# Transposing the normalised x by DMA instead of by TensorE in an encoder layer

### What does this kernel compute?

```python
def _rmsnorm(x, g):
    xf = x.astype(jnp.float32)
    var = jnp.mean(xf * xf, axis=-1, keepdims=True)
    return (xf * lax.rsqrt(var + RMS_EPS) * g.astype(jnp.float32)).astype(x.dtype)

def _layer(x, ...):
    xn = _rmsnorm(x, norm_mix)
    z = xn @ w_in                       # 1024 -> p, q, k, v (512 each), gates (2048)
    gates = jax.nn.sigmoid(g + b_gate)
    g_pool, g_na = gates[..., :D_MODEL], gates[..., D_MODEL:]
    pool_out = _multiscale_pool(p, w_pool_grp, pool_scale) @ w_pool_proj
    na_out = _neighbourhood_attention(q, k, v, rpb) @ w_na_proj
    x = x + (g_pool * pool_out + g_na * na_out) @ w_out
    xn = _rmsnorm(x, norm_mlp)
    hid = jnp.square(jax.nn.relu(xn @ w_ff1))
    return x + hid @ w_ff2              # then a final _rmsnorm
```

### What does the change do?

In the stages the transposes of `xs` are issued by SyncE as transposing DMA transfers from SBUF to SBUF; the six tiles before the first stage keep TensorE. The scheduler's keys of `xnT` and `xn2T` are split by tile of 128 tokens, and two issues are moved: those of the first pair of `xnT` ahead of the loads of the residual, and the last of `xn2T` ahead of the gather of V.

```diff
--- before.py
+++ after.py
@@ -31,6 +31,7 @@
         self.lastw = {}
         self.readers = {}
         self.dsems = {}
+        self.parts = {}
 
     def new_sem(self, name):
         self.nsem += 1
@@ -40,6 +41,8 @@
         return self.stack.enter_context(self.nc.sbuf_tensor(name, shape, dtype))
 
     def op(self, eng, fn, reads=(), writes=(), dsem=None):
+        reads = [p for k in reads for p in self.parts.get(k, (k,))]
+        writes = [p for k in writes for p in self.parts.get(k, (k,))]
         E = self.eng[eng]
         known = E["known"]
         waits = {}
@@ -173,6 +176,8 @@
 def build_nc(seq_lens):
     nc = bass.Bass("TRN2", target_bir_lowering=False, dynamic_dma_scratch_size=4096)
     P = Prog(nc)
+    P.parts = {"xnT%d" % u: ["xnT%d_%d" % (u, i) for i in range(2)] for u in range(4)}
+    P.parts["xn2T"] = ["xn2T_%d" % i for i in range(4)]
     NS_OF = [S // 512 for S in seq_lens]
     NS = sum(NS_OF)
     J = NS * 4
@@ -523,9 +528,13 @@
         sl = j % 2
         norm_prep(xa[:, sl, :], "xa%d" % sl, sl, g1b, "g1b", sl)
 
-    def a_tr(j):
+    def dma_tr(xsslot, dstT, dstkeys, tcol):
+        P.op("sp", lambda e: e.dma_start(out=dstT[:, :, tcol:tcol + 128], in_=xs[:, xsslot, :], transpose=True),
+             reads=["xs%d" % xsslot], writes=dstkeys, dsem="tr%d" % xsslot)
+
+    def a_tr(j, tr=dma_tr):
         us = (j // 2 + 1) % 4
-        norm_tr(j % 2, xnT, ["xnT%d" % us], us * 256 + (j % 2) * 128)
+        tr(j % 2, xnT, ["xnT%d_%d" % (us, j % 2)], us * 256 + (j % 2) * 128)
 
     def blk_keys(blk):
         return ["xnT%d" % ((2 * blk) % 4), "xnT%d" % ((2 * blk + 1) % 4)]
@@ -819,12 +828,12 @@
                 for jj in nxt[2:4]:
                     a_load(jj)
             if bi == 1:
+                for jj in nxt[0:2]:
+                    a_tr(jj)
                 x_res(s)
                 if s + 1 < NS:
                     nls = stage_of[s + 1][1]
                     tab_set(nls == 0, nls == NS_OF[stage_of[s + 1][0]] - 1)
-                for jj in nxt[0:2]:
-                    a_tr(jj)
                 for jj in nxt[2:3]:
                     a_norm(jj)
             if bi == 2:
@@ -839,7 +848,7 @@
             norm_prep(xr[:, tl, :], "xr%d" % tl, 2 + tl, g2b, "g2b", tl % 2)
 
         def n_tr(tl):
-            norm_tr(tl % 2, xn2T, ["xn2T"], tl * 128)
+            dma_tr(tl % 2, xn2T, ["xn2T_%d" % tl], tl * 128)
         if nxt:
             pslot, pkey = ws_acquire(BP)
             p_part(wk8(pslot), pkey, nxt[0:2])
@@ -879,9 +888,9 @@
         if nxt:
             p_part(wk8(pslot), pkey, nxt[2:4])
             ws_release(pslot)
+        n_tr(3)
         if s + 2 <= NS:
             v_gather(s + 2)
-        n_tr(3)
         if s + 1 < NS:
             q_proj(s + 1)
             pooling(s + 1)
@@ -1005,9 +1014,9 @@
     p_norm(0)
     p_norm(1)
     ws_fill(1)
-    a_tr(0)
+    a_tr(0, norm_tr)
     p_norm(2)
-    a_tr(1)
+    a_tr(1, norm_tr)
     p_norm(3)
     cast(gsc[:, 0:1536].bitcast(BF16), c_mask.rearrange("p k v q -> p (k v q)"), "masks")
     ws_fill(1)
@@ -1016,17 +1025,17 @@
     load(bgT[:], b_gate, "bgT")
 
     def rest():
-        a_tr(2)
+        a_tr(2, norm_tr)
         p_norm(4)
-        a_tr(3)
+        a_tr(3, norm_tr)
         p_norm(5)
         cast(amat[:], c_amat, "amat")
         P.op("dve", lambda e: e.memset(qbd[:].rearrange("p a b c d -> p (a b c d)"), 0.0),
              writes=["qbd%d_%d" % (c, hh) for c in range(4) for hh in range(2)])
         ws_fill(1)
         P.op("pool", lambda e: e.dma_start(out=wgn, in_=w_grp.rearrange("g c d -> c g d"), max_dma_last_dim=8192), writes=WGN, dsem="wgn")
-        a_tr(4)
-        a_tr(5)
+        a_tr(4, norm_tr)
+        a_tr(5, norm_tr)
     k_back([0, 1], rest)
     P.op("dve", lambda e: e.memset(vst[:, :, :, 64:65], 1.0), writes=VST)
     v_back([[0, 1], [2, 3, 4, 5]])
```

### Where does the old version spend its time?

How to read it: one execution, slowest core, us unless ns; L and a number is a source line. 1 busy time by engine, 2 the same in 40 slices (tenths; PEclk the granted TensorE clock), 3 DMA queues, 4 the chain that set the end, 5 groups by cost and what they waited for, 6 DMA issues and landing times.

```text
span 4457.4 us, 66999 instructions; the slowest of 8 cores (4439.8 to 4457.4 us)
## 1 busy us (share of the span) xinstructions
PE 4257.8 (96%) x23902; PEld 2115.2 (47%) x24348; DVE 1969.8 (44%) x2973; ACT 1425.3 (32%) x2170; POOL 306.9 (7%) x546
## 2 busy tenths in 40 slices
PE   3789999999999999999999999999999999999999
PEld 1344444444545454545454544445444444454544
DVE  2534444444444444444444354544445443444443
ACT  1323333233333333333333332333333332333321
POOL 1011110000000000010101010000000000000000
PEclk8799999999999999999999999999999999999999
DMA  9898887845454545454545454545554454545443
GB/s 160 228 192 190 172 206 180 230 166 192 159 182 166 181 161 185 163 187 160 191 152 193 152 190 157 193 164 186 176 181 182 178 185 170 197 157 182 166 161 123
DMA packets 208046, 790.71 MB, mean 177 GB/s; under 512 B 23080, under 2 KB 105000, under 8 KB 138216
## 3 DMA queue, kind: packets, MB, share of 16 engines
q1 hardware_dynamic: 143176, 698.81, 44.6%
q0 software_dynamic: 60512, 58.23, 9.6%
q10 hardware_dynamic: 4032, 29.36, 1.7%
HBM read 755.50 MB, written 89.07 MB: 189 GB/s over the span
## 4 chain that ended last, share of the span: by engine, by line
PE 89%; DMA 5%; SPq 2%; issue 1%; DVE 1%; ACT 1%; POOL 0%; DVEq 0%; ACTq 0%; POOLq 0%
PE psum L939 24%; PE psum L912 24%; PE psum L782 11%; PE psum L855 6%; PE psum L802 6%; PE psum L620 3%; PE psum L572 3%; PE psum L547 3%; PE psum L704 2%; PE psum L604 2%; PE psum L643 2%; DMA wring<-w_ff 2%; PE psum L505 1%; SPq L352 1%; DMA vtok<-vd 1%
## 5 line engine op out<-in xcount | busy, mean ns | idle before, releaser
L939 PE MATMUL psum<-wring,arena 128*128 128x512 bf16 x5000 | 1154.1, 380 | 20.0 <-DMA wring<-w_ff 13.6
L912 PE MATMUL psum<-xn2T,wring 128*128 128x512 bf16 x4963 | 1140.8, 381 | 9.6 <-DVE xn2T L478 1.4
L939 PEld LDWEIGHTS psum<-wring,arena 128*128 128x128 bf16 x5120 | 491.1, 98 | 554.2 <-issue 21.6
L912 PEld LDWEIGHTS psum<-xn2T,wring 128*128 128x128 bf16 x5120 | 492.0, 98 | 542.1 <-issue 10.7
L919 DVE TENSOR_TENSOR arena<-rl 128x512 bf16<-128x512 f32 x640 | 443.2, 693 | 606.1 <-ACT rl L917 604.6
L917 ACT ACTIVATE rl<-psum 128x512 f32<-128x512 f32 x640 | 382.2, 597 | 743.4 <-PE psum L912 606.4
L782 PE MATMUL psum<-xnT,wring 128*128 128x512 bf16 x2520 | 602.0, 380 | 2.3 <-issue 0.2
L625 ACT ACTIVATE pTs<-psum 128x1024 bf16<-128x1024 f32 x320 | 327.5, 1024 | 825.2 <-PE psum L620 796.1
L944 DVE TENSOR_TENSOR xr<-psum,xr 128x512 f32<-128x512 f32 x320 | 221.4, 692 | 663.9 <-PE psum L939 659.9
L787 ACT ACTIVATE gsc<-psum,hbT 128x512 f32<-128x512 f32 x320 | 219.3, 687 | 548.8 <-PE psum L782 489.4
L782 PEld LDWEIGHTS psum<-xnT,wring 128*128 128x128 bf16 x2560 | 250.0, 98 | 298.4 <-issue 1.6
(11 more groups left out here) (84 smaller groups left out, 2918.6 us busy)
## 6 DMA issues: line engine op xcount, KB each, us to landing
wring<-wbs SPq DMA_DIRECT2D x487, 1024.0 KB, 6.2
wring<-w_ff POOLq DMA_DIRECT2D x42, 1024.0 KB, 15.5
xr<-x SPq DMA_DIRECT2D x80, 512.0 KB, 7.9
y<-xr SPq DMA_DIRECT2D x80, 512.0 KB, 3.3
xa<-x SPq DMA_DIRECT2D x76, 512.0 KB, 7.1
wbs<-wring ACTq DMA_DIRECT2D x27, 1024.0 KB, 9.7
xn2T<-wbs SPq DMA_DIRECT2D x19, 1024.0 KB, 8.4
vd<-vst SPq DMA_DIRECT2D x19, 520.0 KB, 4.1
```

What stands on the lines that cost most here:

```text
L912: ins = e.matmul(out=pb(b), lhsT=W[:, k, c4 * 128:(c4 + 1) * 128], rhs=xn2T[:, k, :], start=(k == 0), stop=(k == 7))
L939: ins = e.matmul(out=pb(b), lhsT=hidT[:, kg * 8 + k, tl * 128:(tl + 1) * 128], rhs=W[:, k, :], start=(kg == 0 and k == 0), stop=(kg == 1 a ...
```

### How long did it take before?

| what | value |
| --- | --- |
| time, median of 3 runs | 4469.23 us |
| time of the profiled execution | 4458.97 us |
| its span on the slowest core | 4457.4 us |
| TensorE busy (matmuls) | 4257.8 us, 96% |
| VectorE busy | 1969.8 us, 44% |
| ScalarE busy | 1425.3 us, 32% |
| GpSimd busy | 306.9 us, 7% |
| transfers issued by SyncE (queue q1), share of 16 DMA engines | 44.6% |
| chain that ended last, TensorE's share | 89% |

### What did the forecast say?

The prediction took TensorE to bound the kernel, busy for 4257.8 of 4457.4 us. It set 130 us of stalls against 88 us saved, 42 us more: 4510 us, range 4390 to 4700.

### Faster or slower?

Slower: a run takes 1.6% more time than it did.

The changed kernel is slower. The ratio is 1.016, 95% interval 1.0117 to 1.0203, or some 72 us.

The account below looks back on a forecast made before the run.

Parts of the forecast that it names:

- the sum: Over 20 stages: 20 x (1.5 + 5) = 130 us lost against 88 us saved, 42 us more, 4510 us.
- The saving: On TensorE: 154 of 160 tile transposes go, 88 us, about 4.4 us in each of 20 stages, all on the path.
- The losses: In all 20 stages alike: TensorE stalls of 1.5 us in the gate part and 5 us in the middle part, 130 us.
- The gate part: Each stage's gate part: the Square waits for its xs slot until near 2384, TensorE mostly works ahead, 1 to 2 us stall.
- The middle part: Each stage's middle part: late xn2T transposes and held norms delay K evictions, PSUM banks fill, TensorE stalls about 5 us.
- The rival: Both chains of two: a transposing transfer takes 5 us or more, stages end 8 us later, 4630 us; over 2% slower: 0.42.
- that estimate: Transposing DMA of one tile: eight 128x128 blocks in a row at 1309 ns each, 10.5 us, which would be slower still.

### Why was the prediction right in direction and wrong in its sum?

The prediction was 4510 us, some 42 us slower than before: 130 us lost in waits, 6.5 us in each of 20 stages, against 88 us saved on TensorE. The changed kernel is slower by a ratio of 1.016 (1.0117 to 1.0203), some 72 us, and 76 us in the profiled executions. Direction and mechanism were right. The step that failed is the sum, in two of its terms: it put one stall on all 20 stages alike, and it took the busy time of the transposes for the time that TensorE would save. Against the forecast the saving is 19 us smaller, the first three stages lose 36 us more, the last five 11 us more, and the twelve steady ones between them (stages 3 to 14) 29 us less (the start is 2 us shorter).

**The main cause.** A transfer that takes about 7 us to land now stands between the norm and its readers, and the two slots of `xs` are held until it has landed. ScalarE works in order and stands at the next Square (the first step of the next norm); the K evictions, which copy the K products out of PSUM, queue behind it, and TensorE runs out of PSUM banks. In stages 3 to 14 it waits 15.7 us for them and 12.7 us for the gather of V, before the change for neither. With plain copies in place of the transposing transfers the kernel lost nearly the same (ratio 1.0142 to before), so it is not the transposing. With the same copies and four slots for the second norm, so that no norm in the middle part waits, the ratio was 0.9988: 69 us back. Transposing transfers with four slots were not run; that they would give back as much is inferred.

**The second cause, missed.** The sum spread one stall evenly over 20 stages and did not look at the first three. There GpSimd still issues loads that cast weights, the DMA engines are busy for 0.87 to 0.91 of stages 0 and 1 (0.56 in steady stages), a transfer lands after a median of 9.3 us (7.2 in steady stages) and up to 21.4, and TensorE waits 25.6 us for `xn2T` and 20.6 us for the K evictions. These stages grew by 44 of the 76 us of the profiled span. More slots help little there: with plain copies 731.6 us with two slots and 717.0 us with four, as the median of eight cores, against 679.3 us before. That the busy engines are what makes the landings late there is inferred from these numbers and was not tested by itself.

**The saving.** It was put at 88 us, from the busy time of all 1280 blocks. The busy sum overstates it: some of those blocks run at the start, at a median of 311 ns instead of 219, and the rest overlap with their neighbours. In the kernel before, the transposes of two tiles are busy for 1.06 us, but the next product starts 0.89 us after them:

```profile
2422.15 1.06 PE L505 MATMUL psum<-ident,xs 128*128 128x128 bf16 x16
...
2423.04 7.07 PE L547 MATMUL psum<-xnT,wring 128*128 128x512 bf16 x31
```

Where TensorE doesn't wait, the gate part of a steady stage fell from 43.5 to 42.6 us for two tiles, and the middle part, with four slots, from 47.5 to 44.8 us for six: 0.45 us a tile, 69 us for 154 tiles.

**The losses.** 130 us were forecast, 6.5 us in each stage. In sum it was 76 + 69 = 145 us, close by luck: too much in twelve stages, too little in the others. The twelve steady stages grew by 5.5 us and save 0.45 us on each of eight tiles, so a stage loses 5.5 / 12 + 8 x 0.45 = 4.1 us; each of the first three loses 44 / 3 + 3.6 = 18 us. The last three grew by 17 us; there TensorE has less other work and waits 19.0 us for `xn2T`.

**The gate part.** 1 to 2 us of stall a stage were forecast. In one steady stage the Square did wait 7.46 us for its slot, as the forecast had it, but TensorE did not stop; in most steady stages the gate part kept its whole saving (42.6 us against 43.5). With `xnT` alone by DMA the kernel was a hair faster than before (ratio 0.998), its steady stages by 15 us of 2548.

**The middle part.** The mechanism was as forecast (the Square held, K evictions behind it, banks full). 5 us a stage was the forecast; with plain copies, four slots took 40.6 us from the twelve steady stages, 3.4 us each. With `xn2T` alone by DMA the ratio was 1.0207. What was not in the sum: the gather of V stands behind the last transposes, and TensorE waits for it, 12.7 us in twelve stages. In one stage a wait of 2.09 us for it was followed by 3.8 us at a granted clock of 0.56, worth 1.7 us more; behind one of 2.51 us the clock stayed at 1.00.

**The rival.** It was that a transposing transfer is slow in itself, 5 us or more, and that each stage then ends 8 us later, 4630 us. From issue to landing it took a median of 6.8 us for `xn2T`, but at least 3.1, and plain copies of the same size in the same place took 7.5: it is over 5 us, but not by the transposing. The price did not come: a steady stage grew by 0.5 us, one of the first three by 15. The Trainium skill (Advanced Engine Details and Errata, "X-Bar Transpose (TRN2)") says that transposing DMAs are as fast as regular ones on this chip; the landing times here agree, the issue does not. The Trainium skill (VectorE: DVE Perf Modes, "The three transpose paths") gives 1309 ns a block, from which 10.5 us a tile had been estimated; a whole tile of eight blocks landed in 3.1 us here, so the measurement decides against that estimate. The issue is dearer: at the places of `xn2T`, SyncE spent a median of 2.1 us on one that nobody waited for, and 10.6 at worst, against 0.6 and 2.1 us for a plain copy in larger pieces, and in the changed kernel a median of 1.9 us against 0.6 for a plain copy in the same pieces. Such idle transposing transfers beside the old transposes made the kernel slower by a ratio of 1.0134, most of it in the first three stages, where the gather of V behind them came late and TensorE waited 62.1 us for it; the steady stages took 2550.1 us against 2547.8.

**Left open.** Stages 15 and 16 grew by 12 us, and by 7 to 19 us in every run with added transfers; TensorE waits 14.4 us for the weights of the output projection there, 6.8 before the change, and which transfer is in their way was not tried. Nor was a kernel that leaves the first three stages on TensorE, nor one that issues the gather of V ahead of the last transpose again. Part of the time that a slot is held is not landing but standing in line: in one steady stage, the first tile of the second norm was ready at 2455.75 and its transpose was issued at 2469.18, behind the store of V. Issuing it earlier was not tried either.

### What carries over to other kernels?

Moving work from a full engine to DMA pays only if the buffer that the transfer reads is not needed again before it lands: count the slots by the time from the norm to the landing (here a median of 7 us from the issue alone), not by the engine time that was saved. Look at the stretches with a high DMA share one by one, since a transfer that is free in the steady stages can cost 15 us a stage where the DMA engines are busy. And look at what stands behind it in the same in-order queue: here the gather of V was late behind the transposes.

### What did the hardware show that was not expected?

- A transposing transfer holds SyncE for at least 1.2 us, and in the changed kernel for a median of 1.9 us (`xn2T`) and 3.9 us (`xnT`) and up to 8.4 us; a plain copy of the same 256 KB in 256-byte pieces holds it for 0.6 and 0.7 us, and up to 8.3 us (in stage 15).
- Pieces, and the transposing, cost time on the DMA engines. An estimate from the share of SyncE's queue times the span, less that of before, over 154: 2.1 us of all 16 engines for a transposing transfer (1056 packets), 1.5 us for a plain copy into 256-byte pieces, 0.9 us for a contiguous one (144 packets). From issue to landing all three took a median of about 7 to 9 us.
- TensorE's clock fell to its lower level after one wait of 2.09 us between long stretches of full work (granted 0.56 over the next 3.8 us), so that the wait cost 1.7 us on top; after another of 2.51 us it stayed at 1.00.
